# Sums by head and exchange of halves as two rounded products each, in the first projection of a two-layer backbone

### Which function is being tuned?

```python
def rms_norm(x, g):
    xf = x.astype(jnp.float32)
    y = xf * lax.rsqrt(jnp.mean(xf * xf, axis=-1, keepdims=True) + EPS)
    return (y * g.astype(jnp.float32)).astype(x.dtype)

def apply_rope(t, cos, sin):
    half = t.shape[-1] // 2
    t1 = t[..., :half].astype(jnp.float32)
    t2 = t[..., half:].astype(jnp.float32)
    return jnp.concatenate([t1 * cos - t2 * sin, t2 * cos + t1 * sin], axis=-1).astype(t.dtype)
...
    ak = heads_first(rms_norm(ak.reshape(bsz, L, A_KV_HEADS, A_HEAD_DIM), a_kn))
...
        ak = apply_rope(ak, *rope_a)
...
    aq = heads_first(rms_norm(aq.reshape(bsz, L, A_HEADS, A_HEAD_DIM), a_qn))
...
        aq = apply_rope(aq, *rope_a)
```

### Which lines change?

The squares (`sq`) and the normalised values (`nrm`) are split into a rounded high part (ScalarE, a copy) and a low part (VectorE, a subtraction). Each of the two plain products becomes two rounded ones that add up in the same bank. The two constant matrices are copied into rounded form by GpSimd when the stage begins. `res` takes the place of `t1`.

```diff
-        by_head, swap = g.by_head, g.swap
-        raw, sq, rs, nrm, t1, t2, res = (tile(nc, mem, f"a_{x}", [P, 2, BANK]) for x in ("raw", "sq", "rs", "nrm", "t1", "t2", "res"))
+        raw, sq, rs, nrm, t1, t2 = (tile(nc, mem, f"a_{x}", [P, 2, BANK]) for x in ("raw", "sq", "rs", "nrm", "t1", "t2"))
+        res = t1
+        by_head, swap = tile_r(nc, mem, "ones_by_head_rounded", [P, P]), tile_r(nc, mem, "swap_halves_rounded", [P, P])
+        sq_hi, sq_lo, nrm_hi, nrm_lo = (tile_r(nc, mem, f"a_{x}", [P, 2, BANK]) for x in ("sq_high", "sq_low", "nrm_high", "nrm_low"))
...
 (tensor)
-                        pe.wait_ge(tabs_in, 48)
+                        pe.wait_ge(tabs_rounded, 2)
...
-                        pe.wait_ge(squared, v + 1)
+                        pe.wait_ge(sq_split, v + 1)
...
-                        pe.matmul(g.ps[:, 3 + v % 2, 0:n], by_head[:], sq[:, v % 2, 0:n], start=True, stop=True).then_inc(meaned, 1)
+                        pe.matmul(g.ps[:, 3 + v % 2, 0:n], by_head[:], sq_hi[:, v % 2, 0:n], start=True, stop=False)
+                        pe.matmul(g.ps[:, 3 + v % 2, 0:n], by_head[:], sq_lo[:, v % 2, 0:n], start=False, stop=True).then_inc(meaned, 1)
...
-                        pe.wait_ge(normed, v + 1)
+                        pe.wait_ge(nrm_split, v + 1)
...
-                        pe.matmul(g.ps[:, 5 + v % 2, 0:n], swap[:], nrm[:, v % 2, 0:n], start=True, stop=True).then_inc(rotated, 1)
+                        pe.matmul(g.ps[:, 5 + v % 2, 0:n], swap[:], nrm_hi[:, v % 2, 0:n], start=True, stop=False)
+                        pe.matmul(g.ps[:, 5 + v % 2, 0:n], swap[:], nrm_lo[:, v % 2, 0:n], start=False, stop=True).then_inc(rotated, 1)
...
+            @block.gpsimd
+            def _(pool):
+                pool.wait_ge(tabs_in, 48)
+                pool.tensor_copy(by_head[:], g.by_head[:]).then_inc(tabs_rounded, 1)
+                pool.tensor_copy(swap[:], g.swap[:]).then_inc(tabs_rounded, 1)
...
 (scalar, step)
                     if step < U and step % C == 1:
                         ring.round_piece(act, step // C + 1)
+                    if 2 <= step <= U + 1:
+                        v = step - 2
+                        n = units[v][2]
+                        act.wait_ge(normed, v + 1)
+                        if v >= 2:
+                            act.wait_ge(rotated, v - 1)
+                        act.activation(nrm_hi[:, v % 2, 0:n], nrm[:, v % 2, 0:n], ACT.Copy).then_inc(nrm_rounded, 1)
                     if step < U:
...
+                            act.wait_ge(sq_split, step - 1)
                         act.activation(raw[:, step % 2, 0:n], g.ps[:, step % 3, 0:n], ACT.Copy).then_inc(raw_out, 1)
                         act.activation(sq[:, step % 2, 0:n], g.ps[:, step % 3, 0:n], ACT.Square).then_inc(squared, 1)
+                        act.wait_ge(squared, step + 1)
+                        act.activation(sq_hi[:, step % 2, 0:n], sq[:, step % 2, 0:n], ACT.Copy).then_inc(sq_rounded, 1)
...
 (vector, step)
                         ring.split_piece(dve, step // C + 1)
                     if step <= U:
                         v = step - 1
+                        n = units[v][2]
+                        dve.wait_ge(sq_rounded, v + 1)
+                        if v >= 2:
+                            dve.wait_ge(meaned, v - 1)
+                        dve.tensor_tensor(sq_lo[:, v % 2, 0:n], sq[:, v % 2, 0:n], sq_hi[:, v % 2, 0:n], ALU.subtract).then_inc(sq_split, 1)
+                    if 2 <= step <= U + 1:
+                        v = step - 2
+                        n = units[v][2]
+                        dve.wait_ge(nrm_rounded, v + 1)
+                        if v >= 2:
+                            dve.wait_ge(rotated, v - 1)
+                        dve.tensor_tensor(nrm_lo[:, v % 2, 0:n], nrm[:, v % 2, 0:n], nrm_hi[:, v % 2, 0:n], ALU.subtract).then_inc(nrm_split, 1)
+                    if step <= U:
+                        v = step - 1
                         t, a, n = units[v]
                         dve.wait_ge(raw_out, v + 1)
                         dve.wait_ge(rstd, v + 1)
                         if v >= 2:
-                            dve.wait_ge(rotated, v - 1)
+                            dve.wait_ge(nrm_split, v - 1)
                             dve.wait_ge(halves, 2 * (v - 1))
```

More of the change, by code:

```diff
@@ L532, in project_attention @@
     done_after = [max(u for u in range(U) if units[u][0] == t) + 1 - FIRST for t in range(TILES)] + [U - FIRST]
-    names = "raw_in0 raw_in1 w_rounded w_split sine_in product raw_out squared meaned logged rstd normed rotated halves roped res_rounded res_split stored0 stored1"
+    names = "raw_in0 raw_in1 w_rounded w_split sine_in product raw_out squared meaned logged rstd normed rotated halves roped res_rounded res_split sq_rounded sq_split nrm_rounded nrm_split tabs_rounded stored0 stored1"
     PIECES = (3, 0)
@@ L539, in project_attention @@
     with stage(nc, names, [tabs_in, *ada.sems]) as (mem, sems):
-        sine_in, product, raw_out, squared, meaned, logged, rstd, normed, rotated, halves, roped, res_rounded, res_split = sems[4:17]
-        stored = sems[17:19]
+        sine_in, product, raw_out, squared, meaned, logged, rstd, normed, rotated, halves, roped, res_rounded, res_split, sq_rounded, sq_split, nrm_rounded, nrm_split, tabs_rounded = sems[4:22]
+        stored = sems[22:24]
         ada.banks = (7,)
```

### What did one profiled run look like?

The page is one execution under the profiler, slowest core; times in us unless marked ns, Lnnn a source line. Parts: engine busy times, 40 slices in busy tenths (PEclk is TensorE's granted clock), DMA queues, the critical chain, the costliest instruction groups (busy, mean ns, idle before and its releaser), DMA issues. The chain is left out here.

```text
span 3395.7 us, 39358 instructions
## 1 busy us (share of the span) xinstructions
PE 3275.5 (96%) x15202; PEld 2419.9 (71%) x15202; DVE 1921.0 (57%) x2465; ACT 1284.9 (38%) x2109; POOL 701.3 (21%) x383
## 2 busy tenths in 40 slices
PE   6999999999999999999999999889999999999998
PEld 3764445556888888888999878543557788888886
DVE  4425444343766765766685533676675754445444
ACT  5433444445543323432463232542113533233222
POOL 0001777665432001200220100110002410002001
PEclk8998999999999999999999999989999999999999
DMA  8327323222454444555565311103412433334333
GB/s 325 106 83 252 74 63 80 61 55 87 156 166 129 143 130 126 175 174 167 165 210 159 102 45 33 45 38 124 167 62 94 140 127 94 99 94 133 110 93 105
DMA packets 148521, 406.62 MB, mean 120 GB/s; under 512 B 25577, under 2 KB 39689, under 8 KB 145776
## 3 DMA queue, kind: packets, MB, share of 16 engines
q1 hardware_dynamic: 148336, 404.11, 37.7%
HBM read 345.05 MB, written 58.92 MB: 119 GB/s over the span
## 5 line engine op out<-in xcount | busy, mean ns | idle before, releaser
L1761 PE MATMUL psum<-h_high,w_high_and_low 128*128 128x512 f32 (+1 forms) x1536 | 416.3, 356 | 0.0
L1778 PE MATMUL psum<-hid_high,w_high_and_low 128*128 128x512 f32 (+1 forms) x1536 | 413.7, 355 | 1.8 <-DVE hid_low L2029 1.7
L2051 POOL TENSOR_TENSOR squares_then_rstd_of_out<-squares_then_rstd_of_out,square_out 128x512 f32<-128x512 f32 (+1 forms) x69 | 107.0, 1551 | 1265.9 <-ACT square_out L1848 1265.9
L1438 POOL TENSOR_TENSOR probs_added<-probs_added,probs_turned 128x1024 f32<-128x1024 f32 x128 | 308.2, 2408 | 66.6 <-ACT probs_turned L1363 54.0
L1405 DVE TENSOR_REDUCE row_max<-psum 128x1 f32<-128x1280 f32 x120 | 179.0, 1491 | 229.2 <-PE psum L1301 137.2
L1761 PEld LDWEIGHTS psum<-h_high,w_high_and_low 128*128 128x128 f32 x1536 | 272.8, 189 | 44.5 <-issue 4.6
L1778 PEld LDWEIGHTS psum<-hid_high,w_high_and_low 128*128 128x128 f32 x1536 | 272.9, 189 | 43.5 <-DVE hid_low L2029 2.4
L1833 ACT ACTIVATE w_high_and_low<-w_raw 128x1024 fp32r<-128x1024 f32 x192 | 202.4, 1054 | 268.1 <-PE psum L1778 243.0
L2026 DVE TENSOR_TENSOR hid_high<-hid_relu_and_square 128x512 fp32r<-128x512 f32 (+1 forms) x160 | 111.1, 695 | 321.0 <-ACT hid_relu_and_square L1918 320.4
L1761 PE MATMUL psum<-h_low,w_high_and_low 128*128 128x512 f32 (+1 forms) x768 | 271.7, 354 | 0.0
L1778 PE MATMUL psum<-hid_low,w_high_and_low 128*128 128x512 f32 (+1 forms) x768 | 271.7, 354 | 0.0
(11 more groups left out here) (496 smaller groups left out, 6818.9 us busy)
## 6 DMA issues: line engine op xcount, KB each, us to landing
w_raw<-in_ff_w_dram SPq DMA_DIRECT2D x292, 512.0 KB, 3.6
ada_rows_in<-in_ada_w_dram SPq DMA_DIRECT2D x112, 256.0 KB, 3.5
ada_ring<-in_ada_w_dram SPq DMA_DIRECT2D x10, 2048.0 KB, 14.8
w_raw<-in_w_out_dram SPq DMA_DIRECT2D x38, 512.0 KB, 3.6
ada_rows_added<-in_ff_w_dram SPq DMA_DIRECT2D x28, 512.0 KB, 3.7
scratch_spectra<-spectrum_out SPq DMA_DIRECT2D x32, 256.0 KB, 2.0
filter_ring<-scratch_spectra SPq DMA_DIRECT2D x16, 512.0 KB, 3.7
stream_in<-scratch_x SPq DMA_DIRECT2D x27, 256.0 KB, 4.4
```

The source lines that it names most:

```text
L1438: pool.tensor_tensor(total, old, pt[:, i % RING, :, 0:nq], ALU.add).then_inc(added, 1)
L1761: mm = pe.matmul(bank[:, 0:n], x[i % SLOTS][:, k, :], y[:, k, a:a + n], start=(k == 0 and m == 0), stop=(k == KT - 1 and m == 2))
L1778: mm = pe.matmul(bank[:, 0:n], x[i % SLOTS][:, 2 * k + half, :], y[:, k, 0:n], start=(k == 0 and m == 0), stop=(k == HT - 1 and m == 2))
L2051: pool.tensor_tensor(acc_out[:, q % 2, 0:n], acc_out[:, q % 2, 0:n], sq_out[:, v % 2, 0:n], ALU.add).then_inc(added_out, 1)
```

### What were the times without the change?

| | |
|---|---|
| median of three executions | 3396.99 us |
| the profiled execution | 3397.51 us, span 3395.7 us |
| granted TensorE clock, mean | 0.984 of full speed |
| TensorE matmul busy, whole span | 3275.5 us (96%) |
| VectorE, ScalarE, GpSimd busy, whole span | 1921.0, 1284.9, 701.3 us |
| TensorE busy, 90 to 160 us | 10.00 us of each 10 us, clock 1.00 |
| VectorE busy, 90 to 160 us, per 10 us | 3.63 to 5.93 us |
| ScalarE busy, 90 to 160 us, per 10 us | 3.54 to 5.43 us |
| TensorE busy, 160 to 170, 170 to 180, 180 to 190 us | 8.87, 9.88, 7.40 us |

### What did the forecast say?

TensorE was taken to bound the stretch the change touches. Cheaper products save 9.9 us, waits for the splits cost 16.5 us, so about 6.5 us slower: 3403.5 us, range 3394 to 3411.

### What happened to the run time?

Change in run time: +0.3%.

After the change the kernel takes 3406.9 us (median of 12 runs, 3404.28 to 3409.79) where the kernel before takes 3396.85 us (12 runs). The ratio is 1.003, with a 95% interval of 1.0022 to 1.0038: about 10 us slower. The profiled execution's span is 3404.3 us, 8.6 us longer than before.

What follows compares the result with a forecast made beforehand.

Steps and rivals of the forecast that it cites:

- The products' worth: TensorE's sum by head and exchange: 20 wide products save 0.40 us each, 10 narrow ones 0.19 us, about 9.9 us.
- The wait in front of a late sum: Sum by head, weight-split step: sum starts near 163.05, product before ends about 161.07, so TensorE waits 2.0 us.
- The sum of the waits: TensorE's waits for the splits: about 9.5 us up to the last tile, 7 us in the last steps, 16.5 us.
- 16.5 us of waits against 9.9 us saved, about 6.5 us slower: Final balance on TensorE: new waits for the splits set against cheaper sums and exchanges, a net loss of about 6.5 us.
- The strongest way to the other side: VectorE and ScalarE run far enough ahead that nothing waits: 3387 us; faster by over 0.2% had chance 0.12.

### Why was the prediction right on the direction and the waits, and left out the clock?

The forecast was 3403.5 us (3394 to 3411); the kernel took 3406.9 us against 3396.85, 1.003 times as long (1.0022 to 1.0038). Slower by over 0.2% had a chance of 0.41; within 0.2% stood a little higher, at 0.47, since the loss was taken too small. That the total came so near is in part luck: two things that the forecast's sum left out went opposite ways, the clock (about 5 us more inside the stage) and the start of the next stage (3.3 us given back).

**The main cause is the place of one subtraction in VectorE's order.** The sum by head on TensorE needs the low part of the squares, and VectorE makes it only after the whole queue of the step before. After the change TensorE waited 15.3 us for that subtraction, nine times. With the squares alone split (the plain exchange put back) the kernel still took 3406.84 us, so the exchange's split did not make the loss; it cost about as much as its cheaper products gain. With the same instructions as this kernel, but that subtraction moved one place ahead, in front of the normalisation, it took 3393.46 us: 13.4 us less, and 0.9 us of such waits left. In the whole change, moving both subtractions forward, and the rounding of the normalised values with them, took 8.9 of the 10 us back (3398.0 us). The Trainium skill ("TensorE: Matmul & The Clock Gate", Architectural detail) says that the queues of ScalarE and VectorE are strictly first in, first out. The trace agrees: after the change a unit's squares were rounded by 162 us, VectorE sat idle until it began the normalisation at 163.41, and the subtraction started at 167.48, behind the weights' split that had started at 166.34.

**The products' worth: right in mechanism, a little large.** The forecast was that two rounded products in place of each plain one save 9.9 us, by the spacing of neighbouring products. With the rounded products alone, each of one rounded operand taken twice and without any split, the kernel took 3389.14 us against 3397.5, 8.4 us less. Of the rest, 1.3 us went into the wait in front of the last wide exchange, which grew from 1.1 to 2.4 us.

**The wait in front of a late sum: right.** The forecast was a wait of 2.0 us in a step in which VectorE splits weights: the sum 8.17 us after the one before it (154.88 to 163.05), the product between them ending after 6.19 us. Measured after the change: 8.18 us (160.04 to 168.22), the last product's start at 166.00 plus 0.23 us being 6.19 us, and a recorded wait of 1.84 us.

**The sum of the waits: right in total.** The forecast was 16.5 us of waits: 9.5 us up to the last tile and 7 us in the last steps, where no product is left to cover the chain. Recorded were 15.3 us: 7.7 us in steps 3 to 11, 3.35 us in steps 13 and 14, and 4.3 us in step 15, the only one of these without a product of its own. So the two parts fit only if the last steps begin at step 13; counted by the forecast's own words, from step 15 on, the first part was forecast too small (about 11 us were recorded) and the second too large (4.3 us). Each record begins at a modelled end, a little after the time at which the next product could have started, so it is somewhat short.

**The step that failed: "16.5 us of waits against 9.9 us saved, about 6.5 us slower" has no term for TensorE's clock.** After some of the waits TensorE ran at its lower level, 1.2 instead of 2.4 GHz: the granted clock was 0.83 in the stretch of 90 to 100 us and 0.85 in that of 130 to 140, where before it was 1.00. Twice seven products in a row came 0.43 us apart, not 0.23, which is 1.4 us each time; in the last steps sixteen products of the low-rank key took 3.48 us, not 1.92. The last exchange started 12.2 us later than before (173.89 to 186.07). With throwaway products in the waits and no such drop (granted clock 1.00 from 90 to 190 us) it started 7.2 us later (181.13), near the 6.5 us of the forecast. The Trainium skill ("TensorE: Matmul & The Clock Gate", What's actually happening) says that the slow clock is the default and activity releases it. The runs agree: with the waits filled the drops inside the stage were gone.

**What gave some of it back.** At the boundary to the next stage the kernel before waited 2.7 us and began with seven products at the lower clock; after the change the wait was 1.15 us and the clock full. So 12.2 us became 8.9 us at the next stage's first key product (189.74 to 198.65). The kernel with the throwaway products lost its lead at the same place: its total was 3406.7 us. So the clock term is shown inside the stage, where it is 5 us; how much of it reaches the total is not settled. The boundary takes 1.1 us in three of the seven kernels and 2.7 to 3.4 us in the other four, and the traces show what it waits for: in all seven the next stage's first product starts 1.0 to 1.1 us after SyncE's wait for the stage's last store has ended. Before, that store was issued 0.1 us ahead of the end of the key products (179.76 to 179.89); after the change it was issued 2.0 us ahead (189.85 to 191.86), so little of it showed. With the throwaway products it was issued 2.0 us ahead as well (184.90 to 186.93), but SyncE waited 3.5 us for it, against 1.7 us after the change; why it landed late was not tried. The times of the whole kernels follow these marks only to within about 4 us (median time less start of the next stage's key product: 3206.6 to 3210.6 us), and the later stages were not followed.

**The strongest way to the other side** was that VectorE and ScalarE run ahead and the whole saving shows (3387 us). In the order of the change they don't. With both subtractions moved forward the whole change took 3398.0 us, level with the kernel before (ratio 0.9999, 0.999 to 1.0008): the waits in front of the sums were down to 1.0 us, but the exchange waited 5.2 us, for the rounding and the subtraction in its chain. That is still 8.9 us above the rounded products without any split (3389.14 us). So the order was the main cause of the loss against the kernel before, but in the best order tried for the whole change the splits still cost what the products gain; whether another order would do better was not tried.

### What carries over to other kernels?

Cheaper products pay only if what feeds them is ready: when an operand gets a new preparation on another engine, look up what stands ahead of it in that engine's order, and put it where that engine now waits for something else. VectorE's busy shares would not have shown this loss, as it was busy for 3.9 to 7.6 us of each 10 us from 90 to 180 us; the list of who waited for the one new line shows it at once. And a forecast of new waits on TensorE should hold a term for the clock after them.

### What did the runs show that was not expected?

It was not only the longest waits that the clock fell behind. After the change it fell behind waits recorded as 0.86 us (91 us) and 1.06 us (128 us), and not behind those of 2.20 us (148 us) and 1.84 us (168 us). With only the squares split, in the change's order, it was the other way: no drop at 91 us, and the granted clock 0.83 in the stretch of 140 to 150 us, at the wait of 2.20 us. The length of a single wait did not tell whether the clock fell.
